# Late loads one step later, the latents mixed behind two token tiles, and the inverse roots spread from a stationary root column in a mixer step on eight cores

### What is the reference?

```python
def rmsnorm(x, g):
    xf = x.astype(jnp.float32)
    y = xf * lax.rsqrt(jnp.mean(xf * xf, axis=-1, keepdims=True) + EPS)
    return (y * g.astype(jnp.float32)).astype(x.dtype)

def spatial_gate(v, g_sgu, w_s, b_s, n_chunks):
    B, T, _ = v.shape
    vn = rmsnorm(v, g_sgu).reshape(B, n_chunks, T // n_chunks, G_B, DG_B)
    s = jnp.einsum('gts,bcsgd->bctgd', w_s, vn) + jnp.transpose(b_s)[:, :, None]
    return s.reshape(B, T, D_B)

def mixer_layer(x, mod, C0, n0, m0, n_chunks, norm_g, w_in, b_if, g_sgu, w_s, b_s, w_proj_a, w_proj_b, w_out):
    ...
    h = rmsnorm(x, norm_g) * (1 + scale[:, None]) + shift[:, None]
    q, k, v, o, z_a, g_if, u, v_b, z_b, g_a, g_b = split_cols(h @ w_in)
    ...
    h_a, Cn, nn_, mn = mlstm_bidir(heads(q) * (DH_A ** -0.5), heads(k), heads(v), if_pre, C0, n0, m0, n_chunks)
    ...
    y_a = jax.nn.sigmoid(o) * h_a * jax.nn.silu(z_a)
    y_b = u * spatial_gate(v_b, g_sgu, w_s, b_s, n_chunks) * jax.nn.silu(z_b)
    merged = jax.nn.sigmoid(g_a) * (y_a @ w_proj_a) + jax.nn.sigmoid(g_b) * (y_b @ w_proj_b)
    return x + gate[:, None] * (merged @ w_out), Cn, nn_, mn
```

### Which lines change?

GpSimd's late loads wait for one step more each, up to the load of `own_d[1]`, and the load of the first state moves behind the power of the gate's norm. The first four mixing products and their reads stand, on TensorE, behind the second of three token tiles of the step `LATE + 5` and not behind the first. The diagonals are gone: the spread takes the root column, repeated over 128 columns with a step of zero, as the stationary operand, and the identity as the moving one, one token tile at a time. The powers of the first and of the last norm are single instructions over three columns; for the first, the columns are set to 1.0 ahead of it.

```diff
--- before.py
+++ after.py
...
@@ -397,9 +397,6 @@
 
             at = 2 * (u % 2) if u else 4
             return rcol[:, at:at + len(token_tiles(u))]
-
-        def diag(u):
-            return rdiag[:, u % 2, :] if u else rdiag0[:, :]
 
         def shift_of(k):
 
@@ -567,13 +564,7 @@
 
                 def power(u):
                     pool.wait_ge(ms_done, u + 1)
-                    if u:
-                        nc.gpsimd.tensor_tensor(roots(u), roots(u), neghalf[:, 0:1].broadcast_to([P, len(token_tiles(u))]), ALU.pow).then_inc(pow_done, 1)
-                        return
-                    for t, (lo, hi) in enumerate(token_tiles(u)):
-                        w = hi - lo
-                        last = nc.gpsimd.tensor_tensor(roots(u)[0:w, t:t + 1], roots(u)[0:w, t:t + 1], neghalf[0:w, 0:1], ALU.pow)
-                    last.then_inc(pow_done, 1)
+                    nc.gpsimd.tensor_tensor(roots(u), roots(u), neghalf[:, 0:1].broadcast_to([P, len(token_tiles(u))]), ALU.pow).then_inc(pow_done, 1)
 
                 power(0)
                 for u in range(1, NU):
@@ -607,24 +598,24 @@
                 def after(step):
 
                     pool.wait_ge(w_used, STEPS[LATE + step].units[-1] + 1)
-                after(0)
+                after(1)
                 for place, source in ((wsT[:, :, :], ws_t), (wsC[:, :, :], ws_ctx)):
                     pool.dma_start(place, source).then_inc(late_loaded["ws"], 16)
                 pool.dma_start(uz[:, :, :], own_d[2]).then_inc(late_loaded["u"], 16)
-                after(1)
+                after(2)
                 pool.dma_start(bsr[:, :, :], b_s).then_inc(late_loaded["more"], 16)
                 pool.dma_start(sel_raw[:, :, :], select).then_inc(late_loaded["more"], 16)
                 pool.dma_start(trim[:, :, :], tri).then_inc(late_loaded["more"], 16)
-                after(2)
+                after(3)
                 pool.dma_start(qT[:, :, :], own_d[0]).then_inc(late_loaded["q"], 16)
-                after(3)
-                pool.dma_start(Sh[0][:, :, :, :], state_d[0]).then_inc(sh_loaded[0], 16)
                 pool.wait_ge(vms_done, 1)
                 nc.gpsimd.tensor_tensor(vss[:, 1, :], vss[:, 1, :], neghalf[:, 0:1].broadcast_to([P, OWNC + 1]),
                                         ALU.pow).then_inc(vpow_done, 1)
                 after(4)
+                pool.dma_start(Sh[0][:, :, :, :], state_d[0]).then_inc(sh_loaded[0], 16)
+                after(5)
                 pool.dma_start(Sh[1][:, :, :, :], state_d[1]).then_inc(sh_loaded[1], 16)
-                after(5)
+                after(6)
                 pool.dma_start(gateA[:, :, :], own_d[1]).then_inc(late_loaded["o"], 16)
                 after(7)
                 pool.dma_start(mg_sum[:, :, :], own_d[4]).then_inc(late_loaded["gb"], 16)
@@ -664,8 +655,7 @@
                         pool.dma_start(state_out, Sh[0][:, :, :, :]).then_inc(cst_stored, 16)
                 sum_squares(2)
                 pool.wait_ge(yms, 1)
-                nc.gpsimd.tensor_tensor(vss[:, 0, 0:2], vss[:, 0, 0:2], neghalf[:, 0:1].broadcast_to([P, 2]), ALU.pow)
-                nc.gpsimd.tensor_tensor(vss[0:CTXO, 0, 2:3], vss[0:CTXO, 0, 2:3], neghalf[0:CTXO, 0:1], ALU.pow).then_inc(ypow, 1)
+                nc.gpsimd.tensor_tensor(vss[:, 0, :], vss[:, 0, :], neghalf[:, 0:1].broadcast_to([P, OWNC + 1]), ALU.pow).then_inc(ypow, 1)
                 pool.wait_ge(cst_stored, 16)
 
 
@@ -926,7 +916,7 @@
                                                                 start=(K == 0 and q == 0), stop=(K == KT - 1 and q == 2))
                                 if c == OWNC:
                                     last.then_inc(w_used, 1)
-                            if c == 0:
+                            if c == 1:
                                 for name, arg in MID.get(s.i, []):
                                     hook(name, arg)
                     else:
@@ -979,11 +969,12 @@
 
                 def spread(u):
 
-                    pe.wait_ge(diag_done, u + 1)
+                    pe.wait_ge(pow_done, u + 1)
                     bank = norm_bank(u)
-                    for lo, hi in token_tiles(u) if u < 2 else [(0, 2 * P)]:
-                        w = min(hi - lo, P)
-                        last = nc.tensor.matmul(bank[:, P + lo:P + hi], ones[0:w, :], diag(u)[0:w, lo:hi], start=True, stop=True)
+                    for t, (lo, hi) in enumerate(token_tiles(u)):
+                        w = hi - lo
+                        last = nc.tensor.matmul(bank[:, P + lo:P + hi], roots(u)[0:w, t:t + 1].broadcast_to([w, P]), ident[0:w, 0:w],
+                                                start=True, stop=True)
                     last.then_inc(bcast_done, 1)
 
                 def gates(n):
@@ -1234,9 +1225,11 @@
                     for t, (lo, hi) in enumerate(Y_TILES):
                         last = nc.tensor.matmul(sums[t][0:hi - lo, 0:1], part[:, lo:hi], ones[:, 0:1], start=(n == 0), stop=(n == 2))
                 last.then_inc(ycol, 1)
-                pe.wait_ge(ydiag, 1)
+                pe.wait_ge(ypow, 1)
                 for t, (lo, hi) in enumerate(Y_TILES):
-                    last = nc.tensor.matmul(sums[0][:, P + lo:P + hi], ones[0:hi - lo, :], yacc[0:hi - lo, 1, lo:hi], start=True, stop=True)
+                    w = hi - lo
+                    last = nc.tensor.matmul(sums[0][:, P + lo:P + hi], vss[0:w, 0, t:t + 1].broadcast_to([w, P]), ident[0:w, 0:w],
+                                            start=True, stop=True)
                 last.then_inc(ybcast, 1)
 
 
@@ -1268,6 +1261,8 @@
 
                 def mean_square(u):
                     dve.wait_ge(ss_done, u + 1)
+                    if u >= 3:
+                        dve.wait_ge(bcast_done, u - 1)
                     bank = norm_bank(u)
                     if u:
                         nc.vector.tensor_scalar(roots(u), bank[:, 0:len(token_tiles(u))], 1.0 / D, EPS, ALU.mult, ALU.add).then_inc(ms_done, 1)
@@ -1276,15 +1271,6 @@
                         w = hi - lo
                         last = nc.vector.tensor_scalar(roots(u)[0:w, t:t + 1], bank[0:w, t:t + 1], 1.0 / D, EPS, ALU.mult, ALU.add)
                     last.then_inc(ms_done, 1)
-
-                def diagonal(u):
-                    dve.wait_ge(pow_done, u + 1)
-                    if u >= 3:
-                        dve.wait_ge(bcast_done, u - 1)
-                    for t, (lo, hi) in enumerate(token_tiles(u)):
-                        w = hi - lo
-                        last = nc.vector.tensor_scalar(diag(u)[0:w, lo:hi], ident[0:w, 0:w], roots(u)[0:w, t:t + 1], None, ALU.mult)
-                    last.then_inc(diag_done, 1)
 
                 def scale(u):
 
@@ -1689,6 +1675,7 @@
 
                 then(nc.vector.memset(rdiag0[:, 0:P - 2 * N_IF], 0.0))
                 nc.vector.tensor_copy(few[:, C0:], rdiag0[:, 0:P - 2 * N_IF])
+                nc.vector.memset(roots(0), 1.0)
                 dve.wait_ge(c_sig, 1)
                 dve.wait_ge(c_zero, 1)
                 nc.vector.tensor_tensor(csil[:, :, 0:2], cT[:, :, :], csig[:, :, :], ALU.mult).then_inc(c_silu, 1)
@@ -1696,7 +1683,6 @@
                 dve.wait_ge(const_loaded, 16)
                 mean_square(0)
                 take_rows(0)
-                diagonal(0)
                 make_mod(0)
                 scale(0)
                 modulate_pair(0)
@@ -1767,11 +1753,8 @@
                         hook(name, arg)
                         if (name, arg) in YA_AFTER:
                             low_ya(YA_AFTER.index((name, arg)))
-                    for k, n in enumerate(ahead(s)):
+                    for n in ahead(s):
                         split(n)
-                        if k == 0:
-                            for u in ROOTS_AT[i]:
-                                diagonal(u)
                     for u in SCALED_AT[i]:
                         scale(u)
                     if i == FIRST["kv"]:
@@ -1789,10 +1772,6 @@
                 for t, (lo, hi) in enumerate(Y_TILES):
                     last = nc.vector.tensor_scalar(vss[0:hi - lo, 0, t:t + 1], side[Y_BANKS[t]][0:hi - lo, 0:1], 1.0 / D, EPS, ALU.mult, ALU.add)
                 last.then_inc(yms, 1)
-                dve.wait_ge(ypow, 1)
-                for t, (lo, hi) in enumerate(Y_TILES):
-                    last = nc.vector.tensor_scalar(yacc[0:hi - lo, 1, lo:hi], ident[0:hi - lo, 0:hi - lo], vss[0:hi - lo, 0, t:t + 1], None, ALU.mult)
-                last.then_inc(ydiag, 1)
                 dve.wait_ge(ybcast, 1)
                 for n in range(KT // 2):
                     two = yT[:, 2 * n:2 * n + 2, :]
```

(8 more changed lines are left out.)

### What did one profiled run look like?

The page is one execution under the profiler, slowest core; times in us unless marked ns, Lnnn a source line. Parts: engine busy times, 40 slices in busy tenths (PEclk is TensorE's granted clock), DMA queues, the critical chain, the costliest instruction groups (busy, mean ns, idle before and its releaser), DMA issues.

```text
span 825.4 us, 13170 instructions; the slowest of 8 cores (822.3 to 825.4 us)
## 1 busy us (share of the span) xinstructions
PE 796.9 (97%) x5050; PEld 714.6 (87%) x5050; DVE 399.8 (48%) x677; ACT 274.5 (33%) x403; POOL 75.6 (9%) x77
## 2 busy tenths in 40 slices
PE   3799999999999999999999999999999999999995
PEld 1499999999988888888888888877999999999995
DVE  2665979966621223321522232323454744566763
ACT  1266768685530112110310130111325313232242
POOL 1034533300000000000000000000020000000011
PEclk9799999999999999999999999999999999999997
DMA  8999878556750003100310033300477544334751
GB/s 258 340 284 279 257 199 231 181 166 195 202 159 1 1 1 102 52 1 1 103 52 0 1 102 128 103 0 23 120 224 241 156 131 130 107 112 154 190 160 54
DMA packets 29885, 107.39 MB, mean 130 GB/s; under 512 B 3544, under 2 KB 3800, under 8 KB 28544
## 3 DMA queue, kind: packets, MB, share of 16 engines
q1 hardware_dynamic: 26208, 90.44, 36.1%
q0 software_dynamic: 3328, 14.85, 5.7%
q10 hardware_dynamic: 288, 1.26, 0.6%
HBM read 97.22 MB, written 9.32 MB: 129 GB/s over the span
## 4 chain that ended last, share of the span: by engine, by line
PE 93%; DMA 3%; SPq 2%; issue 0%; DVE 0%; POOLq 0%; DVEq 0%; POOL 0%; ACT 0%; ACTq 0%
PE blk L909 37%; PE blk L954 32%; PE blk L925 8%; PE side L1036 5%; DMA mod_b<-w_mod 2%; SPq L489 2%; PE side L1074 2%; PE side L1072 1%; PE blk L879 1%; PE side L1053 1%; PE side L1008 1%; PE blk L891 1%; DMA wlo_raw<-w_units 1%; PE side L1094 1%; PE side L1122 0%
## 5 line engine op out<-in xcount | busy, mean ns | idle before, releaser
L909 PE MATMUL blk<-whi,hrem 128*128 128x512 f32 x896 | 283.1, 392 | 0.0
L909 PEld LDWEIGHTS blk<-whi,hrem 128*128 128x128 f32 x896 | 168.3, 188 | 37.7 <-issue 1.7
L909 PE MATMUL blk<-wlo,hrem 128*128 128x512 f32 x448 | 174.9, 390 | 0.0
L1267 DVE TENSOR_TENSOR wlo<-wlo_raw,whi 128x1024 fp32r<-128x1024 f32 x111 | 140.6, 1288 | 69.6 <-ACT whi L676 66.9
L954 PE MATMUL blk<-hown,whi 128*128 128x272 f32 (+1 forms) x848 | 170.0, 296 | 0.0
L954 PEld LDWEIGHTS blk<-hown,whi 128*128 128x128 f32 x848 | 136.5, 188 | 0.2
L676 ACT ACTIVATE whi<-wlo_raw 128x1024 fp32r<-128x1024 f32 x111 | 114.5, 1052 | 64.5 <-DMA wlo_raw<-w_units 64.4
L1362 DVE SCALAR_TENSOR_TENSOR kslot<-blk,ew,kslot 128x256 fp32r<-128x256 f32 x56 | 27.1, 483 | 218.8 <-ACT vslot L727 218.8
L954 PE MATMUL blk<-hown,wlo 128*128 128x272 f32 (+1 forms) x424 | 128.5, 303 | 0.0
L725 ACT ACTIVATE kslot<-blk,ew 128x256 fp32r<-128x256 f32 x56 | 26.6, 475 | 262.7 <-PE blk L909 247.5
L909 PEld LDWEIGHTS blk<-wlo,hrem 128*128 128x128 f32 x448 | 84.2, 188 | 17.2
(11 more groups left out here) (278 smaller groups left out, 968.3 us busy)
## 6 DMA issues: line engine op xcount, KB each, us to landing
wlo_raw<-w_units SPq DMA_DIRECT2D x111, 512.0 KB, 4.2
hrem_raw<-x_rem SPq DMA_DIRECT2D x14, 512.0 KB, 7.0
mod_a<-w_mod SPq DMA_DIRECT2D x12, 512.0 KB, 15.1
own_d<-stage SPq DMA_DIRECT2D x20, 272.0 KB, 5.0
wlo_end_raw<-w_units SPq DMA_DIRECT2D x9, 512.0 KB, 5.3
hrem_raw<-w_gate SPq DMA_DIRECT2D x4, 1024.0 KB, 7.0
run_state<-state POOLq DMA_DIRECT2D x4, 514.0 KB, 5.3
state_d<-run_state POOLq DMA_DIRECT2D x4, 514.0 KB, 5.4
```

The lines of the kernel that those rows point to most:

```text
L909: last = nc.tensor.matmul(b[:, c, :], hrem[l][:, 2 * s.g + c, K, :], w_part(r, n)[:, k * 512:(k + 1) * 512], start=(K == 0 and q == 0), st ...
L1267: nc.vector.tensor_tensor(w_part(1, n), w_raw(n), w_part(0, n).bitcast(F32), ALU.subtract).then_inc(w_split, 1)
```

### What were the times without the change?

| | |
|---|---|
| median of 3 runs | 832.45 us (830.39 to 832.83) |
| time of the profiled execution | 826.95 us |
| its span, slowest core | 825.4 us (all cores 822.3 to 825.4) |
| PE (matmul) busy | 796.9 us, 97% |
| DVE, ACT, POOL busy | 399.8, 274.5, 75.6 us |
| share of PE in the chain that ended last | 93% |
| granted TensorE clock, cores | 0.986 to 0.995 |

### What was predicted before the run?

The prediction took TensorE, busy for 97% of the span, to set the time. Gains of 1.3 and 1.1 us less 0.35 us made about 2.0 us, so 830.4 us, with 827.0 to 833.0 us expected.

### Did it help?

New time over old: 0.9957, so close to no change.

| | before | after |
|---|---|---|
| median | 832.45 us (830.39 to 833.7) | 827.18 us (826.5 to 828.88) |
| ratio, 95% interval | | 0.9957 (0.9936 to 0.9978) |
| profiled execution: time, span | 826.95, 825.4 us | 826.5, 824.9 us |
| DVE busy | 399.8 us | 388.2 us |

By the ratio of its executions to those of the kernel before, the change made the kernel 0.43% faster, about 3.6 us (1.8 to 5.3 us by the interval). Executions in which the cores of a die ran at a lower clock throughout are left out of the ratios and of the medians of the experiments. The two profiled executions differ by only 0.5 us: the one of before was 5.5 us faster than its own median.

What follows compares the result with a forecast made beforehand.

Steps and rivals of the forecast that it cites:

- 1.3 us from the wait ahead of the mixing: TensorE's wait for the scaled weights should vanish once the mixing starts one token tile later: 1.3 us gained.
- A wait costs its length: TensorE sets the time, so the forecast counted its waiting time and added columns, booking 1.3 us for the mixing wait.
- The loads one step later: nothing: Late loads moved one step later still land ahead of their readers by the steps' lengths: no gain or loss.
- The rival that was named as the strongest: Late loads, bunched with the weight stream, arrive too late; TensorE waits some 5 us, 835.5 us; slower given 0.12.
- 1.1 us from the last norm: Ahead of the last broadcast, one three-column power and no diagonal save 0.37 + 0.61 us and a hand-over of about 0.1.
- 0.35 us lost in the spreads: Seven chunk pairs get two 128-column products instead of one of 256: at most 0.1 us each, 0.05 taken.
- Nothing from the diagonals that leave VectorE: Diagonals leave VectorE early on, where TensorE doesn't wait for them: no gain.
- sum of 2.0 us: Total forecast gain: 1.3 from the mixing wait plus 1.1 from the last norm less 0.35 for the spreads, giving 830.4 us.

### Why was the prediction right in direction and short in size?

The main cause of the measured 0.43% is a wait of TensorE ahead of the mixing of the latents, with a lower clock behind it, that differed from core to core and from execution to execution and that the slowest of the eight cores paid. On one chip, with only the loads and the mixing moved, the kernel was at 0.9956 of its time before (0.9938 to 0.9975), as good as the whole change there, 0.9954. The span of the median core fell by 1.45 us, that of the slowest core by 3.75 us (829.65 to 825.9). In a trace with only the last norm changed, and so with the old mixing and the old loads, the stretch from the last state product to the last product of the values took 135.5 to 140.9 us, by core, and without the excess over 135.3 us the slowest core would have ended 3.5 us sooner; in every trace with the mixing moved, the loads moved or both it took 135.3 us on all eight.

How far this holds: the kernel before itself was traced only in an execution 5.5 us faster than its median, where the same working gives 0.3 us, and in a trace with all spreads changed it gives 0.5 us. That its slower executions lose by this wait is thus read from one trace and from the spans of the slowest cores. On another chip, where the kernel before took 827.2 us and not 831.2 us, the mixing alone and the loads alone each took the wait away, but were worth only 0.13% and 0.18%.

Point by point:

- **1.3 us from the wait ahead of the mixing.** The right place and mechanism, the wrong size: this is the step that failed. 1.3 us was read from one core of one execution. In that execution only two of eight cores waited over 1 us, and it was itself 5.5 us faster than the kernel's median. The trace with only the last norm changed has the wait at 1.1 to 2.5 us on seven of eight cores; that with all spreads changed has it over 1 us on one core, 1.6 us. Taken out together with what lies behind it, by moving the loads and the mixing alone, it was worth 0.44%, about 3.7 us (2.1 to 5.2), and not 1.3.
- **A wait costs its length.** Also wrong here. On the core that waited 2.1 us, the mean granted clock was 0.79 in the 10 us that hold the wait and 0.87 in the next 10, as it stood at 0.51 for 6.9 us behind the wait, the lower of its levels of 2.4 and 1.2 GHz. The stretch came out 5.6 us longer: 2.1 us waited and 3.4 us of slower products. Two others that waited 2.4 and 2.5 us lost 4.2 and 4.3 us. The Trainium skill, in "TensorE: Matmul & The Clock Gate", section "What's actually happening", says that the array runs at 1.2 GHz when idle and at 2.4 GHz once it is kept active. The traces agree as to the two levels and the fall behind idle time; the waits of 1.1 to 1.6 us here were not followed by a lower clock, those of 2.1 to 2.5 us were.
- **The loads one step later: nothing.** Wrong. With the loads alone moved (ratio 0.9982, 0.9971 to 0.9993) the squares of the gate's values, which ScalarE makes behind the splits of two weight units, began 43.5 to 44.6 us after the last state product, and as late as 47.9 us with the old loads. The longest wait of a split for its weight unit between that product and the squares was 2.1 to 2.9 us, by core, with the loads alone moved, and 4.5 to 8.4 us in the trace with only the last norm changed; with the mixing alone moved, on the same chip as the loads alone, it was 2.1 to 5.2 us. The argument looked at who reads the late loads and not at what else was on the way at that time. The rival that was named as the strongest, a stall of 5 us because the late loads land too late, did not come: no trace shows one.
- **1.1 us from the last norm.** Right. From the power to the broadcast it is 1.02 us and was 2.10; from the last weight product to the last broadcast product 5.3 us and was 6.3 to 6.4. On two cores of the whole change it was 4.7 and 4.9 us, in a second trace of it 4.7 us on five and 5.2 on one, and on three with only the last norm changed 4.7: there the broadcast's six passes met a clock not yet lowered in whole or in part, and took down to 1.00 us for 1.70. That further gain was not foreseen. With the last norm alone changed the kernel was at 0.9977 (0.9961 to 0.9992); 1.1 us is inside that interval.
- **0.35 us lost in the spreads.** Nearly nothing was lost. Four passes of 128 columns from the stationary root column take 0.61 us, two of 256 took 0.59, so 0.02 us each.
- **Nothing from the diagonals that leave VectorE.** Right as far as runs can show: VectorE was 11.6 us less busy, and with all spreads changed the kernel was at 0.9972, with only the last norm 0.9977, intervals that overlap almost wholly.

The predicted 830.4 us was thus 3.2 us high by the median, 1.5 us by the ratio (0.9957 * 832.45 = 828.9). The measured 827.18 us is inside the range of 827.0 to 833.0 by 0.2 us; that is owed to the width of the range and to luck, as nothing in the sum stood for the part it left out. The sum of 2.0 us should have been worked out for the slowest of eight cores.

Open: where the loads with the mixing, and all spreads, were measured beside the whole change, the product of the two parts' ratios is 0.993 and the whole 0.9954. The difference is about its own uncertainty; that a time which is the largest of eight makes parts overlap is possible, but no run shows it. Why the kernel before took 831.2 us on one chip and 827.2 us on another isn't known either; on the second of these, the mixing alone gave 0.9987 and the loads alone 0.9982, and neither the two together nor the whole change ran there. That the late loads delayed the weight units by sharing the transfers' capacity is inferred from the moved waits; which of the loads does it wasn't tried. In one trace of the whole change TensorE waits up to 1.7 us for the last low parts of the merge (up to 0.8 us before, up to 1.1 us in the other traces with the old loads); in a second trace of the same kernel at most 0.4 us, so no loss is booked for it.

### What carries over to other kernels?

A wait that one trace shows at 1 us may cost 4 to 6 us on another core or in another execution, where the path behind it hangs on the landing of a transfer and the time is that of the slowest of eight cores: look at the same wait on every core and in more than one execution, and compare the profiled time with the median before building a sum on it. A product that needs a long side chain (squares, power, scaling) is best put where it has a tile of slack, as 2.8 us of independent products (54.5 - 51.7 us, where the mixing starts after the last state product when nothing makes it wait) hid all of the lateness here. And when loads are moved, ask what else is on the queues at that time, not only who reads them.

### What was not expected of the hardware?

- A wait of 2.1 to 2.5 us in a stream of products cost 4.2 to 5.6 us in all, the rest through a mean granted clock of 0.79 to 0.93 in the 10 us that hold the wait and 0.87 to 0.90 in the next 10. The clock was still 1.00 during the wait and fell behind it, when the products ran again.
- In the last norm, behind the same wait of 1.6 us, the six passes ran in 1.00 us where the granted clock was 0.99 and in 1.70 us where it was 0.51. With a wait of 2.6 us no core had them wholly at the higher clock.
- A column repeated with a step of zero as the stationary operand of a float32 product costs no more than a full matrix: 0.61 us for four passes of 128 columns, where four passes of the same size with a full matrix take 0.69 us from start to end.
